# One 512-column key product in place of two 256-column ones in the bodies with quads

**Profiler page.** How to read it: one execution, slowest core, us unless ns; L and a number is a source line. 1 busy time by engine, 2 the same in 40 slices (tenths; PEclk the granted TensorE clock), 3 DMA queues, 4 the chain that set the end, 5 groups by cost and what they waited for, 6 DMA issues and landing times.

```text
span 2045.2 us, 47157 instructions
## 1 busy us (share of the span) xinstructions
PE 2010.7 (98%) x15668; PEld 1829.0 (89%) x15668; DVE 1416.2 (69%) x3066; ACT 1334.8 (65%) x3148; POOL 392.0 (19%) x348
## 2 busy tenths in 40 slices
PE   8999999999999999999999999999999999999998
PEld 8996999999999888888799959999999998888886
DVE  6863589688887666666668534996888876666666
ACT  6740556899999555555566315669999985555554
POOL 0331066422222000000004300764222220000000
PEclk9999999999999999999999999999999999999999
DMA  6412445444444555555553125454444445555554
GB/s 238 137 57 80 168 162 169 165 163 164 164 162 161 190 186 196 193 189 200 186 186 138 44 85 183 157 173 165 164 164 164 158 157 198 185 196 193 189 200 154
DMA packets 47027, 336.73 MB, mean 165 GB/s; under 512 B 5472, under 2 KB 5600, under 8 KB 6752
## 3 DMA queue, kind: packets, MB, share of 16 engines
q1 hardware_dynamic: 46944, 335.61, 47.7%
HBM read 334.54 MB, written 1.05 MB: 164 GB/s over the span
## 4 chain that ended last, share of the span: by engine, by line
PE 92%; DVE 3%; ACT 3%; DMA 1%; issue 1%; SPq 0%; ACTq 0%; DVEq 0%; PEldq 0%
PE ps L841 12%; PE ps L842 12%; PE ps L843 12%; PE ps L873 11%; PE ps L871 11%; PE ps L872 11%; PE ps L425 3%; PE ps L426 3%; PE ps L427 3%; PE ps L764 2%; PE ps L851 1%; PE ps L852 1%; PE ps L441 1%; PE ps L443 1%; PE ps L442 1%; PE ps L558 1%
## 5 line engine op out<-in xcount | busy, mean ns | idle before, releaser
L841 PE MATMUL ps<-h_t_hi,expert_hi 128*128 128x256 f32 x2048 | 591.0, 289 | 3.5 <-ACT big L1068 1.7
L842 PE MATMUL ps<-h_t_lo,expert_hi 128*128 128x256 f32 x2048 | 578.5, 282 | 0.0
L843 PE MATMUL ps<-h_t_hi,expert_lo 128*128 128x256 f32 x2048 | 578.3, 282 | 0.0
L2026 POOL TENSOR_TENSOR expert_lo<-w_ring,expert_hi 128x512 fp32r<-128x512 f32 x204 | 286.9, 1414 | 711.5 <-ACT expert_hi L1063 710.6
L841 PEld LDWEIGHTS ps<-h_t_hi,expert_hi 128*128 128x128 f32 x2048 | 391.7, 191 | 5.5 <-ACT big L1068 2.1
L871 PE MATMUL ps<-expert_hi,act_hi 128*128 128x512 f32 x1008 | 392.1, 389 | 0.0
L872 PE MATMUL ps<-expert_lo,act_hi 128*128 128x512 f32 x1008 | 392.1, 389 | 0.0
L873 PE MATMUL ps<-expert_hi,act_lo 128*128 128x512 f32 x1008 | 392.1, 389 | 0.0
L842 PEld LDWEIGHTS ps<-h_t_lo,expert_hi 128*128 128x128 f32 x2048 | 392.0, 191 | 0.0
L843 PEld LDWEIGHTS ps<-h_t_hi,expert_lo 128*128 128x128 f32 x2048 | 391.6, 191 | 0.0
L1063 ACT CAST expert_hi<-w_ring 128x512 fp32r<-128x512 f32 x512 | 308.2, 614 | 87.6 <-PE ps L843 70.3
(11 more groups left out here) (319 smaller groups left out, 3118.6 us busy)
## 6 DMA issues: line engine op xcount, KB each, us to landing
w_ring<-u_t SPq DMA_DIRECT2D x128, 1024.0 KB, 4.9
w_ring<-v_t SPq DMA_DIRECT2D x128, 1024.0 KB, 4.9
w_ring<-w_in SPq DMA_DIRECT2D x30, 1024.0 KB, 4.9
w_ring<-w_q SPq DMA_DIRECT2D x16, 1024.0 KB, 4.9
w_ring<-w_out SPq DMA_DIRECT2D x8, 1024.0 KB, 4.9
big<-xconst SPq DMA_DIRECT2D x2, 1666.0 KB, 9.6
big<-keys SPq DMA_DIRECT2D x2, 1024.0 KB, 4.9
big<-rows SPq DMA_DIRECT2D x2, 576.0 KB, 11.7
```

What stands on the lines that cost most here:

```text
L841: pe.matmul(o, w_hi[:, c, :], HTH[:, d, :], start=d == 0, stop=False)
L842: pe.matmul(o, w_hi[:, c, :], HTL[:, d, :], start=False, stop=False)
L843: mm = pe.matmul(o, w_lo[:, c, :], HTH[:, d, :], start=False, stop=d == DC - 1)
L2026: pool.tensor_tensor(EL[:, m % 4, :], RING[:, m // 4, (m % 4) * 512:(m % 4 + 1) * 512], EH[:, m % 4, :].bitcast(F32), ALU.subtract).then_i ...
```

**Old kernel.**

| | before |
|---|---|
| median of three runs | 2050.27 us |
| the profiled execution's own time | 2047.11 us |
| its span in the trace | 2045.2 us |
| TensorE busy (matmul) | 2010.7 us, 98% |
| VectorE busy | 1416.2 us, 69% |
| ScalarE busy | 1334.8 us, 65% |
| GpSimd busy | 392.0 us, 19% |
| chain that ended last: TensorE's share | 92% |
| the three key matmuls' lines (L841 to L843) in that chain | 12% each |

**Task.**

```python
def peer_ffn(hn, w_q, sub_keys, u, v):            # hn (256, 1024), u and v (16384, 1024)
    ...                                           # eidx, gate: 8 heads x 16 experts of each token
    act = gelu(einsum('td,ted->te', xb, u[eidx])) * gate
    return einsum('te,ted->td', act, v[eidx])
```

**Change tried.** In the bodies with quads, the high and the low part of the activations lie side by side, so that one matmul of 512 columns multiplies a chunk of `expert_hi` with both; the product with `expert_lo` adds to the second 256 columns. A new VectorE operation adds the two column halves into `u_sums` in SBUF, and the Gelu reads that. The sum, not the Gelu, now frees the PSUM bank. GpSimd takes the casts of halves 3 and 7 and the lows of halves 1, 3, 5 and 7 (before: two lows and no cast), ScalarE keeps six casts, and VectorE keeps four lows. The gate rows on ScalarE and the quads on VectorE are put in another order. The new operations, and the new order on both engines:

```diff
+D_WIDE, P_WIDE, CAST_POOL = (0, 2, 4, 6), (1, 3, 5, 7), (3, 7)
...
-        HTH = sb("h_t_hi", [P, DC, S], F32R)
-        HTL = sb("h_t_lo", [P, DC, S], F32R)
+        HS = sb("h_t_split", [P, DC, 2, S], F32R)
+        HTH, HTL = HS[:, :, 0, :], HS[:, :, 1, :]
...
+        USUM = sb("u_sums", [P, 2, S])
...
+            def wide_half(m, j, first):
+
+                e, f = m // 2, m % 2
+                pe.wait_ge(*wide_lows_made(m, j))
+                if f == 0:
+                    if first and e < 2:
+                        pe.wait_ge(u_act, 4 * QB + e - 1)
+                    else:
+                        pe.wait_ge(u_sum, 4 * (j - QB) + e - 1)
+                w_hi = EH[:, m % 4, :].rearrange("p (c n) -> p c n", c=4)
+                w_lo = EL[:, m % 4, :].rearrange("p (c n) -> p c n", c=4)
+                for c in range(4):
+                    d = 4 * f + c
+                    pe.matmul(PS[:, 4 + e % 2, :], w_hi[:, c, :], HS[:, d, :, :].rearrange("p a n -> p (a n)"), start=d == 0, stop=False, skip_group_check=True)
+                    mm = pe.matmul(PS[:, 4 + e % 2, S:2 * S], w_lo[:, c, :], HTH[:, d, :], start=False, stop=d == DC - 1, skip_group_check=True)
+                mm.then_inc(u_done, 1)
...
             def u_gelu_late(e, j):
 
-                act.wait_ge(u_done, 8 * j + 2 * e + 2)
+                act.wait_ge(u_sum, 4 * (j - QB) + e + 1)
                 act.wait_ge(u_mul, 4 * (j - QB) + e + 1)
-                act.activation(PS[:, 6 + e % 2, 0:S], PS[:, 4 + e % 2, 0:S], ACT.Gelu).then_inc(u_act, 1)
+                act.activation(PS[:, 6 + e % 2, 0:S], USUM[:, e % 2, :], ACT.Gelu).then_inc(u_act, 1)
...
                 split(4)
+                if quads:
+                    gate_rows(2, q + 2, 0, 4)
                 split(5)
                 u_gelu_late(0, j)
                 if quads:
-                    gate_rows(2, q + 2, 0, 6)
+                    gate_rows(2, q + 2, 4, 8)
                 split(6)
+                if quads:
+                    gate_rows(0, q + 3, 0, 3)
                 u_gelu_late(1, j)
-                split(7)
...
+                gate_rows(0, q + 3, 3, 6)
                 split(8)
+                gate_rows(0, q + 3, 6, 8)
                 split(9)
                 u_gelu_late(2, j)
...
+            def u_sums(e, j):
+
+                dve.wait_ge(u_done, 8 * j + 2 * e + 2)
+                dve.wait_ge(u_act, 4 * j + e - 1)
+                dve.tensor_reduce(USUM[:, e % 2, :], PS[:, 4 + e % 2, :].rearrange("p (a n) -> p n a", a=2), AX.X, ALU.add).then_inc(u_sum, 1)
...
-                u_lows(4, j)
-                u_lows(5, j)
+                wide_lows(4, j)
+                u_sums(0, j)
                 quad_step(0)
                 hot_step(0)
-                u_lows(6, j)
                 u_muls(0, j, q + min(1, quads))
+                wide_lows(6, j)
+                u_sums(1, j)
+                u_muls(1, j, q + min(1, quads))
                 quad_step(1)
...
+            def wide_cast_pool(m, j):
+
+                pool.wait_ge(uring[m // 4], 16 * (j + 1))
+                pool.wait_ge(u_done, 8 * j + m - 3)
+                pool.tensor_copy(EH[:, m % 4, :], RING[:, m // 4, (m % 4) * 512:(m % 4 + 1) * 512]).then_inc(u_hi_pool, 1)
...
-                with pool.Fori(QB, N_BODY) as j:
-                    for m in P_FEW:
-                        u_lows(m, j)
+                for j in range(QB, N_BODY):
+                    for m in P_WIDE:
+                        if m in CAST_POOL:
+                            wide_cast_pool(m, j)
+                        wide_lows(m, j)
```

More of the change, by code:

```diff
@@ L281, in trunk @@
         u_lo_pool = sem("u_lo_pool")
+        u_hi_pool, u_sum = sem("u_hi_pool"), sem("u_sum")
         u_hi, u_lo, u_done, u_act = sem("u_hi"), sem("u_lo"), sem("u_done"), sem("u_act")
@@ L309, in u_lows_made, with wide_lows_made, wide_cast @@
             if m in D_MANY:
-                return u_lo, 2 * (FREE - 1) + 6 * (j - FREE) + D_MANY.index(m) + 1
-            return u_lo_pool, 8 + 6 * (FREE - 1) + 2 * (j - FREE) + P_FEW.index(m) + 1
+                return u_lo, 2 * (FREE - 1) + D_MANY.index(m) + 1
+            return u_lo_pool, 8 + 6 * (FREE - 1) + P_FEW.index(m) + 1
+        def wide_lows_made(m, j):
+            if m in D_WIDE:
+                return u_lo, 2 * (FREE - 1) + 6 + 4 * (j - QB) + m // 2 + 1
+            return u_lo_pool, 8 + 6 * (FREE - 1) + 2 + 4 * (j - QB) + m // 2 + 1
+        def wide_cast(m, j):
+            return u_hi, 8 * QB + 6 * (j - QB) + m + 1 - (m > 3)
         block = ctx.enter_context(nc.Block())
@@ L364, in _ @@
                     next_u(j, True)
-                for j in range(FREE + 1, N_BODY):
-                    next_u(j, False)
+                next_u(QB, False)
+                for j in range(QB + 1, N_BODY):
+                    for i in range(2):
+                        sp.wait_ge(*wide_lows_made(4 * i + 2, j - 1))
+                        sp.wait_ge(*wide_lows_made(4 * i + 3, j - 1))
+                        sp.dma_start(RING[:, i, :], u_t[l, 2 * j + i]).then_inc(uring[i], 16)
                 sp.wait_ge(passed, 4)
@@ L371, in _ @@
                 for i in range(2):
-                    sp.wait_ge(*u_lows_made(4 * i + 2, N_BODY - 1, False))
-                    sp.wait_ge(*u_lows_made(4 * i + 3, N_BODY - 1, False))
+                    sp.wait_ge(*wide_lows_made(4 * i + 2, N_BODY - 1))
+                    sp.wait_ge(*wide_lows_made(4 * i + 3, N_BODY - 1))
                     sp.dma_start(RING[:, i, :], v_t[l, i]).then_inc(vring[i], 16)
@@ L853, in quad, with u_and_quads @@
                 mm.then_inc(quad_done, 1)
-            def u_and_quads(j, after):
+            def u_and_quads(j, after, first=False):
                 for m in range(8):
-                    u_half(m, j, False)
+                    wide_half(m, j, first)
                     if m in after:
@@ L962, in _ @@
                     u_half(m, FREE, False)
-                with pe.Fori(QB, N_BODY - 1) as j:
+                u_and_quads(QB, (1, 4, 6), True)
+                with pe.Fori(QB + 1, N_BODY - 1) as j:
                     u_and_quads(j, (1, 4, 6))
@@ L1115, in u_and_gates @@
                 if quads:
-                    gate_rows(2, q + 2, 0, 6)
+                    gate_rows(2, q + 2, 4, 8)
                 split(6)
+                if quads:
+                    gate_rows(0, q + 3, 0, 3)
                 u_gelu_late(1, j)
-                split(7)
-                if quads:
-                    gate_rows(2, q + 2, 6, 8)
-                    gate_rows(0, q + 3, 0, 4)
+                if last:
+                    split(8)
+                    split(9)
+                    u_gelu_late(2, j)
+                    split(10)
+                    u_gelu_late(3, j)
+                    split(11)
+                    return
+                gate_rows(0, q + 3, 3, 6)
                 split(8)
+                gate_rows(0, q + 3, 6, 8)
                 split(9)
                 u_gelu_late(2, j)
-                if quads:
-                    gate_rows(0, q + 3, 4, 8)
+                split(10)
                 if quads == 3:
-                    gate_rows(1, q + 4, 0, 2)
-                split(10)
+                    gate_rows(1, q + 4, 0, 6)
                 u_gelu_late(3, j)
-                split(11)
                 if quads == 3:
-                    gate_rows(1, q + 4, 2, 8)
+                    gate_rows(1, q + 4, 6, 8)
             def v_split(m, j, first):
@@ L1357, in _ @@
                 u_gelu(2, FREE)
-                u_pair(3, FREE)
+                u_split(2, QB, False)
                 u_gelu(3, FREE)
@@ L1826, in u_lows, with wide_lows @@
                 dve.tensor_tensor(EL[:, m % 4, :], RING[:, m // 4, (m % 4) * 512:(m % 4 + 1) * 512], EH[:, m % 4, :].bitcast(F32), ALU.subtract).then_inc(u_lo, 1)
+            def wide_lows(m, j):
+                dve.wait_ge(*wide_cast(m, j))
+                dve.tensor_tensor(EL[:, m % 4, :], RING[:, m // 4, (m % 4) * 512:(m % 4 + 1) * 512], EH[:, m % 4, :].bitcast(F32), ALU.subtract).then_inc(u_lo, 1)
+            def u_sums(e, j):
+                dve.wait_ge(u_done, 8 * j + 2 * e + 2)
+                dve.wait_ge(u_act, 4 * j + e - 1)
+                dve.tensor_reduce(USUM[:, e % 2, :], PS[:, 4 + e % 2, :].rearrange("p (a n) -> p n a", a=2), AX.X, ALU.add).then_inc(u_sum, 1)
             def v_lows(m, j):
@@ L1863, in quad_step @@
                     if i < quads:
-                        gated(i, q + i, done + i)
+                        gated(i, q + i, done + (0, 2, 3)[i])
                 def hot_step(i):
@@ L1869, in hot_step @@
                         hots(i, q + 3 + i, False)
[L1871 to L1878, removed]
-                u_lows(4, j)
-                u_lows(5, j)
+                wide_lows(4, j)
+                u_sums(0, j)
                 quad_step(0)
                 hot_step(0)
-                u_lows(6, j)
                 u_muls(0, j, q + min(1, quads))
```

(38 more changed lines are left out.)

**Effect.** New time over old: 1.0512, so slower.

The kernel takes 2151.64 us (median of 4 runs, 2151.26 to 2152.44) against 2048.03 us before: ratio 1.0512, 95% interval 1.049 to 1.0534. It is 103.6 us slower, 2.35 us for each of the 44 bodies with quads.

A forecast was written before the change was run, and what follows sets the result against it. TensorE was taken to bound the changed bodies: its stream would lose 19 us from 2048.03, with about 5 us of the gain lost on VectorE. The forecast was 2036 us, range 2029 to 2056.

The forecast's parts named there:

- VectorE 12.0 of 12.4 us: Changed bodies: VectorE's 10.7 us, less two lows of 0.72, plus four sums of 0.68, nearly fills a 12.4 us body.
- GpSimd 8.7 us of its own: Changed bodies: six GpSimd operations at 1.46 us hold about 8.7 us, if a cast costs what a low does.
- about 5 us in all: Part of the gain expected lost on tight VectorE: sums precede the PSUM bank's release and the Gelu, which VectorE awaits.
- The strongest way to the other side: VectorE bounds: 12.0 us work plus about 1.2 waits, 13.2 a body, about 2067 us; no own chance, slower overall 0.20.
- 12.8: Body before the change: 32 groups at 0.359 us plus three quads of about 0.44, expected to become 12.4.
- VectorE's sum: Each added sum of 512 elements costs 0.68 us, from reduces of 256 and 768 elements (0.411 and 0.953).
- the 19 us forecast: TensorE's stream in the changed bodies: 1408 groups, each 0.0137 us shorter, lose 19 us, the whole gain on the path.
- A wide chunk: TensorE group of one 512-column and one 256-column matmul: 0.345 us in place of 0.359 for three of 256.

**Why the prediction was wrong.**

The prediction was 2036 us, faster, with a range of 2029 to 2056. The kernel took 2151.6, 103.6 us more than before.

**The main cause.** After the change VectorE, not TensorE, sets the length of a body: the four added sums fill its room, and hold-ups on it then lengthen the body; the largest are collisions with GpSimd. In the trace of the kernel after, VectorE's hot comparison (the one that makes a quad's one-hot rows) takes 2.30 us when a low on GpSimd began 0.07 us earlier, and 1.21 when GpSimd is idle. Of a body of 15.7 us, 2.87 are such standstill. With GpSimd's casts and lows cut to 16 of 512 columns, and VectorE's program untouched, the comparison was back at 1.23 us and the kernel at 2054.1 us: 97.5 of the 103.6 us gone. With all the work done but GpSimd's lows held back until the comparisons had ended, it took 2106.6 us, 45 less; of the rest its trace shows that VectorE's lows now collided (1.07 us each in the mean, 0.69 unhindered) and that TensorE began to wait for GpSimd, but not how much each cost.

The Trainium skill's page "SBUF — State Buffer", section "SBUF: two separate sides", says that VectorE and GpSimd share a pair of ports, that whichever of a VectorE operation with two SBUF inputs and a GpSimd operation that reads SBUF starts first has it for the whole instruction, and that the other stands still. The traces agree: the comparison, with two SBUF inputs, ends 1.08 us after GpSimd's low of 1.29 us has ended, as if it had stood still until then; the sum, which reads PSUM, keeps its 0.68 us beside a low, and in the kernel before, where VectorE began first, GpSimd's low took 1.77 us in place of 1.28.

**The step that failed.** The prediction added up each engine's operations at the durations they had when GpSimd ran two lows a body: VectorE 12.0 of 12.4 us, GpSimd 8.7 us of its own. For what VectorE's tight room might cost it set about 5 us in all, for the sums in front of the bank's release and of the Gelu. That operations of the two engines hold each other up it put at nothing, without a reason. In the body read that term is 2.87 us of VectorE's time, some 126 us over 44 such bodies (an estimate). With six operations on GpSimd, two comparisons and a low of each body meet one in progress, at the same place in each body of the stretch read: a cast on ScalarE releases GpSimd's low, which starts 0.06 or 0.07 us before VectorE starts the comparison. The trace before held the hint: a low on GpSimd of 1.77 us beside one of 1.28.

**It takes both.** With the new shares on GpSimd but three 256-column matmuls and no sums, the kernel took 2050.0 us, though comparisons stood still there too (1.68 us in the mean): VectorE had room. With the wide product but sums of 16 of 256 pairs, the rest left out, it took 2043.0 us, and TensorE was busy for the whole of the 30 us read. With the sums but the old shares, no comparison collided, and it took 2151.7 us all the same: VectorE then had 13.1 us of work and 2.4 of waits, mostly for casts on ScalarE that stand behind gate rows, and TensorE waited for GpSimd's lows too (8.3 us of 160, beside 11.1 for the sums). So a full VectorE is the condition; in the change as made the collisions are most of what is paid, and taking them out by giving the work back cost as much as it gained. Whether another order would have avoided that is open.

**The strongest way to the other side**, as the prediction called its main rival, was named with the right engine: VectorE as the bound, 13.2 us a body, 2067 us. That is what is left with GpSimd cut to 16 columns: 13.2 us a body, 2054 us, hardly more than the 13.03 us a body of before (the prediction had taken 12.8 for it). It lacked the 2.87 us of collisions in a body.

**What held.** VectorE's sum was put at 0.68 us and took 0.680, and VectorE's own work, put at 12.0 us a body, is 11.8 without the collisions. The 512-column product does shorten TensorE's stream, by less than the 19 us forecast: with both the sums and GpSimd's work cut to 16 columns the 44 bodies took 562 us, against 573 in the kernel before and 578 with the new shares and 256-column matmuls, 11 to 16 us less. A wide chunk took about 0.354 us in that trace (540.11 to 542.94 us for eight), not 0.345.

**What to carry to other kernels.**

Before work is moved to GpSimd, look which VectorE operations have two inputs in SBUF and whether GpSimd's operation will be in progress when they start; price a collision at what is left of the other's operation, and expect to pay most of it if VectorE has no room (97.5 us came back here). An engine that is put at over 90% by adding up rows of the old schedule, in program order and in a loop with two others, should be weighed as the new bound. Here a gain of some 10 ns in a group of matmuls did not pay for one operation of 0.68 us to every eight groups, on an engine that had been busy for 25.06 of 30 us.

**What was new about the hardware.**

The standstill depends on who starts first, by as little as 0.07 us, and it is stable: in the kernel after the same two comparisons of each body took 2.30 to 2.33 us, body after body in the stretch read, and the third 1.21. Length does not protect the second comer: a GpSimd cast of 16 columns, 0.23 us where it met no comparison, took 0.92 us in the mean behind one.
